# Hybrid decoder step on one core: the sample rows' index scores in four lumps instead of two, and TensorE's loops written out

## The chip, the cores and the metric

One core of one Trainium2 chip runs the whole kernel in one launch. The metric is the device time in microseconds, median of the runs. Engines are called as the profile calls them: PE (TensorE), PEld (its weight loads), DVE (VectorE), ACT (ScalarE), POOL (GpSimd), SP (SyncE, which here issues most DMAs).

## What is computed

Two decoder layers over 592 columns of tokens: 64 sample tokens (8 sequences of 8), 16 meta tokens and 512 prompt tokens, model width 1024. Layer 0 is sparse attention beside a gated delta rule, layer 1 a gated linear recurrence (HGRN2); each is followed by a squared-ReLU MLP of width 4096. What matters here:

```python
rel = relu(einsum('bqhd,bsd->bqhs', qi, ikf))            # 4 index heads
score = einsum('bqh,bqhs->bqs', wi * idx_scale, rel)     # one score per query and key
_, sel = top_k(score, k_sel)                             # the query attends to these keys alone
...
x = x + square(relu(norm(x) @ w_up)) @ w_down            # after every layer
```

For a sample sequence the keys are 256 from a paged cache and its 8 new ones.

## The kernel before, in words

Everything is kept with features on the 128 partitions and the 592 tokens along the free dimension. The weights (200 tiles of 128x1024 float32) come by DMA into a ring of four; ACT and DVE split each tile into a high and a low part (`act_w_hi`, L401; `dve_w_lo`, L405), and PE multiplies one tile per **unit** (`pe_unit`, L408; its matmuls are all L419): 8 slices of the contraction, three products each, two halves of 296 columns, so 48 matmuls a unit. A unit waits for its split weights (`w_lo`) and for its pair of PSUM banks (`bank_free`).

PE's program, in order: 24 units of layer 0's input projection, the attention (`pe_attention`), the delta rule, 8 units of output projection, the first MLP (`pe_ffn(0, ...)`, 64 units), 24 units of layer 1's input projection (`pe_odd`), the values, the recurrence, 8 units, the second MLP (`pe_ffn(1, ...)`, 64 units), the last norm. An MLP is four steps of 16 units: eight of the first matrix, eight of the second. In the kernel before PE executes step 0 from written-out code and steps 1 to 3 as a hardware loop (`nc.tensor.Fori`, L529), whose body has 768 matmuls; each matmul comes with a weight load. `pe_odd` loops in the same way over two times eight units (L444). A loop that runs n times jumps back n-1 times: twice in each MLP, once in `pe_odd`. ACT, DVE and SP have loops of their own for the same units.

The attention is a pipeline written out by hand over 19 pieces of work m: 16 prompt pieces (four 128-row tiles t = 1 to 4, four pairs of heads each, with 144, 272, 400 and 528 keys), two for the samples, one for the meta tokens. At step m each engine has, in its own order:

- PE (`pe_attention`, L1558): the logits of m+2 (L1417), the transposes of m (L1485, L1488), the values of m-1 (L1526, L1536), and after some steps a **lump** of the sample rows' index scores (`pe_sample_scores`, L1270). The logits of m+2 wait for DVE's maxima of m+1, the transposes for DVE's scaling of m.
- DVE (`dve_attention`, L1577): the scaling of m (L1464, L1467), the maxima of m+2 (L1443, L1446), one round of the samples' **choice** if there is one, a copy of the transposed head of m (L1511), and after some steps two weighted score heads (`dve_scores`, L1306 and L1308).
- ACT (`act_attention`, L1602): the exponentials of m+1 (L1455), the copies of the transposes (L1501), the output (L1544), and the relus of the sample scores (L1294).

The sample scores are four heads, two to a half. A half is 16 matmuls against the cached keys (L1280; the trace has two records for each) and two against the new ones (L1284). Its first lump also waits for the cache pages (`pages_in`, DMAs on SP's queue). `SCORES_PE` says after which steps PE has a lump, `SCORES_IN` after which ACT and DVE take two heads. The choice (`dve_choose`, L1311) finds each sample row's 50 best keys in eleven pieces: one to begin (L1319, L1323), six rounds of replace and maximum (L1326, L1328), three short ones (L1332 to L1341), and the last, which writes the mask (L1350 to L1354). When the maxima of the first sample piece are next (m = 14), what is left of the choice is done at once; then PE expands the mask to 128 rows (`pe_expand`, L1359) and DVE copies it (`dve_expand`, L1364).

Of the kernel before, what the change touches and what calls it, by code (L numbers as in the profile page):

```python
# [28 lines left out]
NS, QS = 8, 8  # L29
SAMP = NS * QS  # L30
# [6 lines left out]
PAST, PAGE = 256, 128  # L37
# [4 lines left out]
A_HEADS, KVH, HD = 8, 2, 64  # L42
# [15 lines left out]
Q0, K0, V0, Z0, IK0, AK0, IQ0, AQ0 = 0, 4, 8, 12, 16, 17, 18, 20  # L58
# [89 lines left out]
def hybrid_step(nc, x, consts, keep, at, w, wsmall, vecs, stconv, sdelta, shgrn, kvpages, ptab,  # L148
                y, krows, vrows, ikrows, convo_p, convo_s, delta_p, delta_s, hgrn_p, hgrn_s):
    ctx = ExitStack()  # L150
    with ctx:
# [3 lines left out]
        def sem(name):  # L155
            return ctx.enter_context(nc.semaphore(name))

        ps = ctx.enter_context(nc.psum_tensor("ps", [P, 8, 512], F32))
        def overlay(*parts):

            with ExitStack() as inner:
                return [inner.enter_context(nc.sbuf_tensor(*a)) for a in parts]
# [4 lines left out]
        x_lo, hid, _, wsp, x_hi = overlay(("x_lo", [P, KT, T], F32R), ("hid", [P, 2, GROUP, T], F32R),  # L167
                                          ("gap", [P, NARENA - NX - NSPLIT - 2 * GROUP * T], F32),
                                          ("wsp", [P, 2, 2, KT * P], F32R), ("x_hi", [P, KT, T], F32R))
# [17 lines left out]
        def region(a, *dims):  # L187
            n = int(np.prod(dims))
            assert a + n <= NARENA, (a, dims)
            v = arena[:, a:a + n]  # L190
            if len(dims) == 1:
                return v
            if len(dims) == 2:
                return v.rearrange("p (a b) -> p a b", a=dims[0])
            return v.rearrange("p (a b c) -> p a b c", a=dims[0], b=dims[1])
# [11 lines left out]
        proj = region(0, 24, T)  # L207
# [14 lines left out]
        def sg(name):  # L222
            if name not in S:
                S[name] = sem(name)
            return S[name]
# [182 lines left out]
        def pe_unit(base, per, i, j, x, first=None, free=False, ks=tuple(range(KT)), order=tuple(range(KT))):  # L408

            nc.tensor.wait_ge(w_lo, base + per * i + j + 1)  # L410
            m0 = base if base < Units.out_o else base - VUNITS
            nc.tensor.wait_ge(bank_free, m0 + 1 + per * i + j)
            wh, wl = wsp[:, j % 2, 0, :], wsp[:, j % 2, 1, :]
            for k in ks:
                if first:
                    first(k)
                for a, b in ((wh, x[0]), (wh, x[1]), (wl, x[0])):
                    for e in range(2):
                        mm = nc.tensor.matmul(ps[:, 2 * (j % 2) + e, 0:HALF], a[:, k * P:(k + 1) * P],  # L419
                                              b[:, k, e * HALF:(e + 1) * HALF],  # L420
                                              start=(k == order[0] and a is wh and b is x[0]),
                                              stop=(k == order[-1] and a is wl))
                if free and k < KT - 1:
                    mm.then_inc(sg("x_free"), 1)
            if ks[-1] == order[-1]:
                mm.then_inc(w_used, 1)

        X_SPLIT = (x_hi, x_lo)
        HID = (hid[:, 0], hid[:, 1])

        def x_tiles(n):

            return lambda k: nc.tensor.wait_ge(sg("x_split"), KT * n + k + 1)
# [5 lines left out]
        def pe_odd(u0, n):  # L439
            for j in range(GROUP):  # L440
                pe_unit(u0, GROUP, 0, j, X_SPLIT, x_tiles(n) if j == 0 else None)
                if j == 0:
                    pe_norm(2)
            with nc.tensor.Fori(1, 3) as i:  # L444
                for j in range(GROUP):
                    pe_unit(u0, GROUP, i, j, X_SPLIT)

# [69 lines left out]
        STEP, STEPS = 2 * GROUP, U_FFN // (2 * GROUP)  # L517

        def pe_ffn(n, u0):
            def step(i):  # L520
                for j in range(GROUP):
                    pe_unit(u0, STEP, i, j, X_SPLIT, x_tiles(3 * n + 3) if j == 0 and isinstance(i, int) else None)
                    if j == 0 and isinstance(i, int):
                        pe_norm(2 * n + 1)
                for j in range(GROUP, STEP):
                    pe_unit(u0, STEP, i, j, HID, (lambda k: nc.tensor.wait_ge(
                        sg("hid_split"), 4 * GROUP * n + GROUP * i + k + 1)) if j == GROUP else None)
            step(0)
            with nc.tensor.Fori(1, STEPS) as i:  # L529
                step(i)  # L530

        def act_ffn(n, u0, more=True):
# [734 lines left out]
                nc.tensor.matmul(ps[:, idx_bank(n), 0:W], proj[b:b + HD, IQ0 + hd // 2, COL0[t]:COL0[t] + R],  # L1267
                                 proj[b:b + HD, IK0, HEAD:HEAD + W], start=True, stop=True).then_inc(sg("idx_mm"), 1)

        def pe_sample_scores(half):  # L1270

            if half == 0:
                nc.tensor.wait_ge(sg("pages_in"), 16 * NS * NPG)
                nc.tensor.wait_ge(sg("sq_ready"), 3)
            else:
                nc.tensor.wait_ge(sg("idx_rel"), IDX_HEADS * (NT - 1) + 2)
            for s in range(NS):
                for e in range(2):
                    b = slice(HD * e, HD * (e + 1))
                    nc.tensor.matmul(ps[0:SAMP, 1 + 2 * e, 0:PAST], iqpad[b, half, s, :], pages[b, s, :, 1, :],  # L1280
                                     start=(s == 0), stop=(s == NS - 1))
            for e in range(2):
                b = slice(HD * e, HD * (e + 1))
                nc.tensor.matmul(ps[0:SAMP, 1 + 2 * e, PAST:PAST + SAMP], proj[b, IQ0 + half, 0:SAMP],  # L1284
                                 proj[b, IK0, 0:SAMP], start=True, stop=True).then_inc(sg("idx_mm"), 1)

        def act_scores(i, heads_=range(IDX_HEADS)):
            t, R, W = SEL[i]
# [264 lines left out]

        SCORES_PE, SCORES_IN = (1, 3), (2, 4)

        def pe_attention():  # L1558
            nc.tensor.wait_ge(bank_free, U_EVEN + 2)
# [17 lines left out]
        def dve_attention(link, choice):  # L1577
            nc.vector.wait_ge(sg("l2_done"), 8)
            for e in range(2):
                nc.vector.memset(pmT[e][0:SAMP], 0.0)  # L1580
            dve_att_max(0, link)
            dve_att_max(1, link)
            for m in range(N_MIX):
                dve_att_scale(m, link)
                if m + 2 < N_MIX:
                    if m + 2 == PAIRS:
                        for _ in choice:
                            pass
                        for a in range(2):
                            dve_expand(a, link)  # L1590
                    dve_att_max(m + 2, link)
                next(choice, None)
                dve_att_head(m)
                if m in SCORES_IN:
                    first = 2 * SCORES_IN.index(m)
                    dve_scores(NT - 1, link, [first, first + 1])
                    if first:
                        for _ in choice:
                            pass
                        choice = dve_choose(NT - 1, link)  # L1600
# [897 lines left out]
```

## Time and profile before

| | |
|---|---|
| runs of the kernel before | 1877.15, 1882.43, 1883.07 us; median 1882.43 |
| the profiled execution, its own time | 1884.89 us |
| its span, first to last instruction | 1883.1 us (1.8 us less) |
| PE busy | 1739.7 us, 92% of the span |
| DVE / ACT / POOL busy | 52% / 33% / 14% |
| mean granted clock of TensorE | 0.931 of 2.4 GHz |

The page of the profile gives shares of the whole span. The attention lies at 241 to 331 us, the two MLPs at 538 to 966 and 1430 to 1867 us. A timeline row reads: start and length in us, engine, line, operation, what it writes and reads, how many instructions were merged, and in brackets how long the engine had stood before it and what released it; "issue" there means that it waited for nothing that the profile shows. TensorE's clock has two levels, 2.4 GHz (1.00) and 1.2 GHz (0.50).

### The profile page before, as it was taken

How to read it: one execution, taken by the hardware profiler on the slowest of the kernel's cores; microseconds unless marked ns; L12 is line 12 of the kernel's file. 1: busy time of each engine (PE TensorE's matmuls, PEld its weight loads, DVE VectorE, ACT ScalarE, POOL GpSimd, SP SyncE). 2: the span in 40 equal slices, each digit the busy share in tenths (PEclk: the TensorE clock that was granted, in tenths of full speed). 3: DMA queues.
4: the chain of work that ended last, by engine and by line, in shares of the span. 5: the costliest groups of instructions: out<-in, count | busy, mean ns of one | idle time of the engine just before them, and what ended most of it. 6: DMA issues, size and time to landing. Idle time of an engine off the chain costs nothing.

```text
span 1883.1 us, 34479 instructions
## 1 busy us (share of the span) xinstructions
PE 1739.7 (92%) x14366; PEld 1636.9 (87%) x14366; DVE 974.8 (52%) x1584; ACT 624.4 (33%) x1088; POOL 263.9 (14%) x315
## 2 busy tenths in 40 slices
PE   6899978799899999999999999688789999999996
PEld 6888845798899999999999997566689999999896
DVE  6599857673554454544542232576445444344343
ACT  5234435242432121212322325666433212121121
POOL 1135300261110000000000000655211000000001
PEclk9999979797999999999999999677789999999998
DMA  7112220100322222222222221111122222222221
GB/s 213 35 57 68 99 60 2 45 3 1 118 77 81 79 79 79 81 86 78 75 72 87 81 78 67 41 56 49 59 68 79 79 80 88 81 68 79 69 79 52
DMA packets 37352, 133.06 MB, mean 71 GB/s; under 512 B 4832, under 2 KB 7856, under 8 KB 36704
## 3 DMA queue, kind: packets, MB, share of 16 engines
q1 hardware_dynamic: 35552, 122.11, 20.0%
q0 software_dynamic: 1088, 6.25, 0.9%
q8 instruction: 105, 1.72, 0.4%
q10 hardware_dynamic: 576, 2.73, 0.4%
q14 instruction: 31, 0.25, 0.0%
HBM read 119.90 MB, written 10.84 MB: 69 GB/s over the span
## 4 chain that ended last, share of the span: by engine, by line
PE 82%; DVE 10%; issue 3%; ACT 2%; DMA 1%; POOL 1%; SPq 1%; DVEq 0%; ACTq 0%; POOLq 0%
PE ps L419 64%; PE ps L1764 3%; PE ps L2178 1%; PE ps L2167 1%; DVE arena L1326 1%; DVE best L1328 1%; PE ps L909 1%; PE ps L932 1%; DMA h<-in_x 1%; DVE wsp L405 1%; PE ps L929 1%; DVE arena L698 1%; PE ps L2193 1%; PE ps L1280 1%; PE ps L2142 1%
## 5 line engine op out<-in xcount | busy, mean ns | idle before, releaser
L419 PE MATMUL ps<-x_hi,wsp 128*128 128x296 f32 x4096 | 746.6, 303 | 31.7 <-DVE wsp L405 14.8
L419 PEld LDWEIGHTS ps<-x_hi,wsp 128*128 128x128 f32 x4096 | 623.8, 191 | 40.3 <-DVE wsp L405 27.2
L401 ACT ACTIVATE wsp<-ring 128x1024 fp32r<-128x1024 f32 x200 | 212.0, 1060 | 889.8 <-PE ps L419 870.0
L419 PE MATMUL ps<-x_lo,wsp 128*128 128x296 f32 x2048 | 451.3, 302 | 4.2 <-issue 4.2
L419 PE MATMUL ps<-hid,wsp 128*128 128x296 f32 x3072 | 420.9, 299 | 0.0
L419 PEld LDWEIGHTS ps<-hid,wsp 128*128 128x128 f32 x3072 | 420.0, 188 | 0.0
L419 PEld LDWEIGHTS ps<-x_lo,wsp 128*128 128x128 f32 x2048 | 338.9, 192 | 4.8 <-issue 4.8
L405 DVE TENSOR_TENSOR wsp<-ring,wsp 128x1024 fp32r<-128x1024 f32 x200 | 246.8, 1235 | 55.9 <-ACT wsp L401 54.8
L501 DVE TENSOR_TENSOR arena<-ps,arena 128x592 f32<-128x592 f32 x64 | 49.5, 774 | 221.5 <-PE ps L419 221.5
L563 DVE TENSOR_SCALAR sq<-ps 128x592 f32<-128x592 f32 x64 | 49.5, 774 | 217.7 <-PE ps L419 217.7
L300 POOL TENSOR_TENSOR rn<-sq 128x592 f32<-128x592 f32 x4 | 6.9, 1734 | 847.1 <-ACT sq L282 847.1
L476 DVE TENSOR_TENSOR arena<-ps,arena 128x592 f32 x24 | 18.6, 774 | 107.7 <-PE ps L419 99.1
L541 ACT ACTIVATE hid<-sq 128x592 fp32r<-128x592 f32 x64 | 44.9, 701 | 32.3 <-DVE sq L565 32.3
L1764 PE MATMUL ps<-wsp,x_hi 128*128 128x512 f32 (+1 forms) x160 | 50.2, 394 | 1.1 <-DVE arena L476 1.1
L504 DVE TENSOR_TENSOR h<-h,arena 128x592 f32<-128x592 f32 x64 | 49.6, 776 | 2.2
L565 DVE TENSOR_TENSOR sq<-sq 128x592 f32<-128x592 f32 x64 | 49.6, 775 | 2.2
L577 DVE TENSOR_TENSOR hid<-sq,hid 128x592 fp32r<-128x592 f32 x64 | 49.1, 768 | 0.8 <-ACT hid L541 0.8
L303 POOL TENSOR_TENSOR rn<-rn,sq 128x592 f32<-128x592 f32 x20 | 34.5, 1724 | 96.5 <-ACT sq L282 96.5
L374 DVE SCALAR_TENSOR_TENSOR x_lo<-h,vec,x_hi 128x592 fp32r<-128x592 f32 x32 | 31.5, 1013 | 22.6 <-ACT x_hi L369 22.5
L2015 DVE TENSOR_TENSOR sq<-sq,arena 128x256 f32<-128x256 f32 (+2 forms) x38 | 25.8, 679 | 29.1 <-ACT sq L1893 23.6
L495 DVE TENSOR_TENSOR h<-h,ps 128x592 f32<-128x592 f32 x16 | 12.3, 769 | 54.2 <-PE ps L419 54.2
L1764 PEld LDWEIGHTS ps<-wsp,x_hi 128*128 128x128 f32 (+1 forms) x160 | 28.6, 180 | 9.5 <-issue 1.3
(361 smaller groups left out, 1959.9 us busy)
## 6 DMA issues: line engine op xcount, KB each, us to landing
ring<-in_w SPq DMA_DIRECT2D x200, 512.0 KB, 3.5
arena<-in_shgrn SPq DMA_DIRECT2D x8, 512.0 KB, 3.6
out_hgrn_s<-arena SPq DMA_DIRECT2D x8, 512.0 KB, 3.0
arena<-in_kvpages SPq DMA_DIRECT2D x16, 192.0 KB, 2.6
h<-in_x SPq DMA_DIRECT2D x4, 592.0 KB, 11.1
out_y<-xn SPq DMA_DIRECT2D x1, 2368.0 KB, 7.0
arena<-in_sdelta POOLq DMA_DIRECT2D x1, 2048.0 KB, 7.6
out_delta_s<-arena POOLq DMA_DIRECT2D x1, 2048.0 KB, 7.4
```

Source lines behind the costliest of these rows:

```text
L303: eng.tensor_tensor(rn[:, :], rn[:, :], sq[:, k % 2, :], ALU.add).then_inc(sg("norm_add"), 1)
L374: nc.vector.scalar_tensor_tensor(out=x_lo[:, k, :], in0=h[:, k, :], scalar=ln_scale(n, k), in1=x_hi[:, k, :].bitcast(F32), op0=ALU.mult, o ...
L401: nc.scalar.activation(wsp[:, j % 2, 0, :], ring[:, j % SLOTS, :], ACT.Copy).then_inc(w_hi, 1)
L405: nc.vector.tensor_tensor(wsp[:, j % 2, 1, :], ring[:, j % SLOTS, :], wsp[:, j % 2, 0, :].bitcast(F32), ALU.subtract).then_inc(w_lo, 1)
L419: mm = nc.tensor.matmul(ps[:, 2 * (j % 2) + e, 0:HALF], a[:, k * P:(k + 1) * P], b[:, k, e * HALF:(e + 1) * HALF], start=(k == order[0] an ...
L501: nc.vector.tensor_tensor(pairs(scaled[:, j % 2, :]), ps[:, 2 * (j % 2):2 * (j % 2) + 2, 0:HALF], pairs(rt), ALU.mult).then_inc(bank_free, 1)
L504: nc.vector.tensor_tensor(h[:, k, :], h[:, k, :], scaled[:, j % 2, :], ALU.add).then_inc(sg("h_new"), 1)
L541: nc.scalar.activation(hid[:, 0, j, :], sq[:, j % 2, :], ACT.Copy).then_inc(sg("hid_hi"), 1)
L563: nc.vector.tensor_scalar(pairs(sq[:, j % 2, :]), pr, 0.0, None, ALU.max).then_inc(bank_free, 1)
L565: nc.vector.tensor_tensor(sq[:, j % 2, :], sq[:, j % 2, :], sq[:, j % 2, :], ALU.mult)\
L577: nc.vector.tensor_tensor(hid[:, 1, j, :], sq[:, j % 2, :], hid[:, 0, j, :].bitcast(F32), ALU.subtract).then_inc(sg("hid_split"), 1)
L1764: mm = nc.tensor.matmul(ps[0:ROWS[t], v_bank(a, t), :], x[:, 2 * q + k, c], w_[:, 512 * k:512 * (k + 1)], start=(q == 0 and k == 0 and x i ...
```

## The change

The two `Fori` loops of PE become Python loops, so that all their instructions stand in the program one after the other. In the attention a half of the sample scores is cut in two lumps of four sequences each, after steps 1, 2, 4 and 5 (before: whole halves after 1 and 3); ACT and DVE take the heads after steps 3 and 6 (before 2 and 4), so that the choice starts two steps later; from step 10 on DVE does two of its pieces in a step.

```diff
-            with nc.tensor.Fori(1, 3) as i:
+            for i in range(1, 3):
                 for j in range(GROUP):
                     pe_unit(u0, GROUP, i, j, X_SPLIT)
...
-            step(0)
-            with nc.tensor.Fori(1, STEPS) as i:
+            for i in range(STEPS):
                 step(i)
...
-        def pe_sample_scores(half):
-
-            if half == 0:
+        def pe_sample_scores(part):
+            half, late = divmod(part, 2)
+            if part == 0:
                 nc.tensor.wait_ge(sg("pages_in"), 16 * NS * NPG)
                 nc.tensor.wait_ge(sg("sq_ready"), 3)
-            else:
+            if part == 2:
                 nc.tensor.wait_ge(sg("idx_rel"), IDX_HEADS * (NT - 1) + 2)
-            for s in range(NS):
+            for s in range(NS // 2 * late, NS // 2 * (late + 1)):
...
-            for e in range(2):
...
+            if late:
+                for e in range(2):
...
-        SCORES_PE, SCORES_IN = (1, 3), (2, 4)
+        SCORES_PE, SCORES_IN = (1, 2, 4, 5), (3, 6)
...
-                next(choice, None)
+                for _ in range(2 if m >= 10 else 1):
+                    next(choice, None)
                 dve_att_head(m)
```

On PE in the attention, before, from the values of step 0 to the logits of piece 6 (`64x256` are the cached keys, L1280, `64x64` the new ones):

```order
L1526 MATMUL ps<-xn,tokm 64x128 x2
L1536 MATMUL ps<-sq,tokm 64x128 x2
L1280 MATMUL ps<-arena 64x256 x16
L1284 MATMUL ps<-arena 64x64 x2
L1417 MATMUL ps<-arena 128x272 x2
L1485 MATMUL ps<-cst,sq 128x128
...
L1417 MATMUL ps<-arena 128x272 x2
...
L1280 MATMUL ps<-arena 64x256 x16
L1284 MATMUL ps<-arena 64x64 x2
L1417 MATMUL ps<-arena 128x272 x2
```

And in the changed kernel, the first two of its four lumps, in the same stretch (the line of the cached keys is L1279 there):

```order
L1536 MATMUL ps<-sq,tokm 64x128 x2
L1279 MATMUL ps<-arena 64x256 x8
L1417 MATMUL ps<-arena 128x272 x2
...
L1536 MATMUL ps<-sq,tokm 64x128 x2
L1279 MATMUL ps<-arena 64x256 x8
L1284 MATMUL ps<-arena 64x64 x2
L1417 MATMUL ps<-arena 128x272 x2
```

A half's 16 matmuls now have the logits, transposes and values of one step between their two halves.

On DVE at the end of the prompt pieces, before, from the last maxima of a prompt piece (step 13) to the copies of the expanded mask (step 14):

```order
L1446 TENSOR_SCALAR mx<-mx 128x2
L1335 TENSOR_SCALAR cnt<-cnt 64x1
L1336 SCALAR_TENSOR_TENSOR arena<-cst,arena 64x304
L1511 COPY sq<-ps 16x256
L1464 RECIPROCAL rsum<-rsum 128x2
L1467 TENSOR_SCALAR sq<-sq,rsum 128x528
L1467 TENSOR_SCALAR rn<-rn,rsum 128x528
L1339 SCALAR_TENSOR_TENSOR arena<-arena,cnt 64x304
L1341 TENSOR_TENSOR arena<-arena 64x304
...
L1354 TENSOR_TENSOR arena<-arena,cst 64x64
L1364 COPY arena<-ps 128x336 x2
```

And in the changed kernel:

```order
L1446 TENSOR_SCALAR mx<-mx 128x2
L1339 SCALAR_TENSOR_TENSOR arena<-arena,cnt 64x304
L1341 TENSOR_TENSOR arena<-arena 64x304
...
L1354 TENSOR_TENSOR arena<-arena,cst 64x64
L1511 COPY sq<-ps 16x256
L1464 RECIPROCAL rsum<-rsum 128x2
L1467 TENSOR_SCALAR sq<-sq,rsum 128x528
L1467 TENSOR_SCALAR rn<-rn,rsum 128x528
L1364 COPY arena<-ps 128x336 x2
```

The head copy and the scaling of step 14 have moved from ahead of the last pieces of the choice to behind them.

On PE at the end of the second MLP, before: the jump into the loop, its last units, and the jump back.

```order
L419 MATMUL ps<-hid,wsp 128x296 x384
L529 UNCONDITIONAL_BRANCH
...
L410 REGISTER_ALU
L419 MATMUL ps<-hid,wsp 128x296 x48
L529 REGISTER_ALU
L529 COMPARE_AND_BRANCH
L341 MATMUL ps<-rn,cst 128x296 x2
```

In the changed kernel the same place has `L419 MATMUL ps<-hid,wsp 128x296 x384` and then L341: no branch and no register instruction is left in PE's MLP code.

## Rows read from the trace of the kernel before

**Rows 1.** The page: TensorE's granted clock in 40 slices of the span.

```profile
PEclk9999979797999999999999999677789999999998
```

**Rows 2.** Waits of PE, whole span: line, releaser, us in total, times, longest.

```profile
PE ps L419 <- issue: 8.1, 4, 2.3
```

**Rows 3.** Chain of waits, MLPs and projection: start, length, what (xmatmuls).

```profile
546.27 419.84 PE ps L419 x3072
...
970.11 152.52 PE ps L419 x1104
...
1641.71 1.01 issue
1642.72 0.98 PE ps L419 x3
1643.71 1.81 issue
1645.52 106.70 PE ps L419 x765
```

**Rows 4.** Stretches, the second MLP's steps 2 and 3; columns in the first row.

```profile
core 0: us, PE busy (x) PEld busy (x) DVE busy (x) ACT busy (x) POOL busy (x), PEclk, DMA share, GB/s
...
1640.92:1752.24 111.32, 107.67 (x768) 107.07 (x768) 48.44 (x56) 22.60 (x24) 0.00 (x0) 0.97 0.24 77
1752.24:1864.38 112.14, 107.77 (x769) 107.54 (x770) 47.30 (x55) 26.44 (x30) 9.68 (x6) 0.97 0.16 53
```

**Rows 5.** DMA queues, 1638 to 1650 us: packets, MB, share of 16 engines.

```profile
q8 instruction: 3, 0.05, 1.6%
```

**Rows 6.** DMA queues of step 1 of the first MLP, 644.71 to 749.67 us.

```profile
q8 instruction: 6, 0.10, 0.4%
```

**Rows 7.** All DMA queues of its steps 2 and 3, 749.67 to 959.59 us.

```profile
q1 hardware_dynamic: 4464, 16.25, 23.5%
q14 instruction: 1, 0.01, 0.0%
```

**Rows 8.** Timeline of PE, 251 to 272 us: lumps, one step between.

```profile
251.95 6.18 PE L1280 MATMUL ps<-arena 64*64 64x256 f32 x32 [1.52 <-DMA arena<-in_kvpages]
...
263.68 5.36 PE L1280 MATMUL ps<-arena 64*64 64x256 f32 x32
...
269.08 0.73 PE L1417 MATMUL ps<-arena 64*128 64x272 f32 x4
...
271.14 0.73 PE L1417 MATMUL ps<-arena 64*128 64x272 f32 x4
```

**Rows 9.** Timeline of DVE, 258 to 316 us: waits, a step, the end.

```profile
258.95 0.44 DVE L1443 CUSTOM_DVE_ANT_0 arena<-ps,arena 128x272 f32<-128x272 f32 x1 [8.32 <-PE ps L1417]
...
262.36 0.43 DVE L1443 CUSTOM_DVE_ANT_0 sq<-ps,arena 128x272 f32<-128x272 f32 x1
...
264.17 0.63 DVE L1467 TENSOR_SCALAR arena<-arena,rsum 128x272 f32<-128x272 f32 x2
269.86 0.44 DVE L1443 CUSTOM_DVE_ANT_0 arena<-ps,arena 128x272 f32<-128x272 f32 x1 [5.05 <-PE ps L1417]
...
308.43 0.42 DVE L1511 COPY sq<-ps 16x256 f32<-16x256 f32 x1
...
309.49 0.49 DVE L1467 TENSOR_SCALAR rn<-rn,rsum 128x528 f32<-128x528 f32 x1
...
311.32 0.22 DVE L1354 TENSOR_TENSOR arena<-arena,cst 64x64 f32<-64x64 f32 x1
...
316.08 0.51 DVE L1443 CUSTOM_DVE_ANT_0 arena<-ps,arena 128x336 f32<-128x336 f32 x1 [1.21 <-PE ps L1427]
```

**Rows 10.** Stretches of the attention, columns as in rows 4.

```profile
277.50:308.30 30.80, 23.87 (x232) 16.74 (x228) 28.39 (x91) 18.58 (x55) 0.00 (x0) 1.00 0.01 2
308.30:311.70 3.40, 0.15 (x5) 0.05 (x1) 3.00 (x11) 1.72 (x6) 0.00 (x0) 1.00 0.00 0
311.70:318.50 6.80, 6.80 (x38) 4.08 (x40) 2.36 (x8) 0.20 (x1) 0.00 (x0) 0.50 0.00 0
```

More of the change, by code:

```diff
@@ L521, in step @@
                 for j in range(GROUP):
-                    pe_unit(u0, STEP, i, j, X_SPLIT, x_tiles(3 * n + 3) if j == 0 and isinstance(i, int) else None)
-                    if j == 0 and isinstance(i, int):
+                    pe_unit(u0, STEP, i, j, X_SPLIT, x_tiles(3 * n + 3) if i == 0 and j == 0 else None)
+                    if i == 0 and j == 0:
                         pe_norm(2 * n + 1)
@@ L1281, in pe_sample_scores @@
                                      start=(s == 0), stop=(s == NS - 1))
-            for e in range(2):
-                b = slice(HD * e, HD * (e + 1))
-                nc.tensor.matmul(ps[0:SAMP, 1 + 2 * e, PAST:PAST + SAMP], proj[b, IQ0 + half, 0:SAMP],
-                                 proj[b, IK0, 0:SAMP], start=True, stop=True).then_inc(sg("idx_mm"), 1)
+            if late:
+                for e in range(2):
+                    b = slice(HD * e, HD * (e + 1))
+                    nc.tensor.matmul(ps[0:SAMP, 1 + 2 * e, PAST:PAST + SAMP], proj[b, IQ0 + half, 0:SAMP],
+                                     proj[b, IK0, 0:SAMP], start=True, stop=True).then_inc(sg("idx_mm"), 1)
         def act_scores(i, heads_=range(IDX_HEADS)):
```

## The prediction

> **What bounds the kernel now.** I first read the granted clock on the page: 9 in most slices, 6 to 8 only in the stretches of many small matmuls, the attention (the 7s early on) and the recurrence [rows 1]. The kernel is PE's: busy 92% of the span. So I asked next what PE waits for in the MLPs. In the whole span the unit matmuls (L419) stand four times for "issue", 8.1 us together [rows 2]. The chain of waits says where. The whole first MLP, after its first unit, is one piece of 3072 matmuls in 419.84 us, 136.7 ns each, with no gap [rows 3]. The second has two breaks, and both lie where PE jumps back in its loop, at 1641 and 1753 us. At the first, PE ends a step, waits, runs three matmuls, waits 1.81 us more, and then needs 106.70 us for the other 765, which at 136.7 ns would be 104.6 [rows 3]. The steps that begin with the breaks last 111.32 and 112.14 us, and the granted clock in them is 0.97 [rows 4]; 768 matmuls at 136.7 ns are 104.96.
>
> What PE waits for there is read from the DMA queues. In the 12 us around the first jump back, three instruction packets come [rows 5]; step 1 of the first MLP needed six for all its 105 us [rows 6]; and steps 2 and 3 of the first MLP needed none on that queue: it is missing from their list [rows 7]. So a loop of the first MLP is run again from what is already on the chip, and the same loop of the second MLP is fetched anew at each jump back. Since the two loops have the same body, I take the difference to be where their code happens to lie.
>
> The attention is bound otherwise. DVE stands for 8.32 us behind the first lump of sample scores and 5.05 us behind the second [rows 9]; from 277.5 to 308.3 us it is busy 28.39 of 30.80 us, PE 23.87 [rows 10], so there DVE sets the pace. At the end, PE has to expand the mask: from the mask's last write at 311.32+0.22 to the first sample maximum at 316.08 are 4.54 us [rows 9], in which TensorE is at its lower level, 0.50 [rows 10].
>
> **The change, part by part.**
>
> *The second MLP's loop written out.* It removes both jumps back. The loss: 111.32 + 112.14 - 2 x 104.96 = 13.5 us [rows 3, 4]. About two thirds are waits for code, the rest matmuls at the lower clock after them. In their place stands straight code, 6 packets a step. What that costs the trace does show: step 1 of the first MLP is fetched as straight code [rows 6] and lies inside the piece without a gap [rows 3], as do the steps that fetched nothing. **Term: -13.5.** The waits I take as certain to recur; were the clock not to fall behind them in some executions, the loss that goes would be two thirds, some 9 us, the small end.
>
> The Trainium skill ("Runtime: NRT & Kernel Launch", "Instruction fetch mechanics") says that a taken branch whose target lies outside the pages held forces a fetch before execution goes on. By the rule taken alone all five jumps back would stall; two did in this trace [rows 3], so the sum goes by those two.
>
> *The other two loops.* The first MLP's two jumps cost nothing now [rows 3], so nothing is gained; the fetches that come back there (two steps, 12 packets) are hidden as in step 1. In layer 1's projection 1104 matmuls take 152.52 us, 1.6 more than at 136.7 ns [rows 3]; were all of it the one jump, 1.6 is the most to gain. I take 0: no "issue" wait there is among the four of rows 2, which are those of the second MLP (two at each jump). **Term: 0**, between -1.6 and 0. The register instructions that go with the loop stood beside running matmuls: 0.
>
> *Four lumps instead of two.* A lump delays the next logits on PE, for which DVE's maxima wait; with them wait DVE's head copy, scaling and score heads, queued behind. A step's own work on PE, logits to logits, is 271.14 - 269.08 = 2.06 us [rows 8]; on DVE, maxima to the end of the scaling, 264.17 + 0.63 - 262.36 = 2.44 [rows 9]. So a step hides about 0.4 us of a lump and no more. A whole lump took 6.18 and 5.36 us [rows 8], a half one is 3.1 or 2.7. Now: 8.32 + 5.05 = 13.4 us of waits. Then: the first half lump still waits for the pages (1.52 us [rows 8]), so 8.32 - 3.1 = 5.2; the second 3.1 - 0.4 = 2.7; the third and fourth 2.7 - 0.4 = 2.3 each; together 12.5. The score heads move two steps later and cost DVE and ACT the same there. That is 0.9 less; I take half of it, since PE's own work of a step is longer where the clock is low, and hides less. **Term: -0.5**, between -2 (the step hides twice as much of each lump) and +1 (it hides nothing).
>
> *The choice.* DVE does the same eleven pieces, two a step from step 10. What is moved is the order at the end: the last two pieces now precede the head copy of step 13 and the scaling of step 14, which take 308.43 to 309.49+0.49, 1.55 us [rows 9]. These then lie beside PE's expansion, where DVE stands now (4.54 us less two copies). **Term: -1.5.** If PE keeps its upper clock there, the stretch at 0.50, 6.80 us of work [rows 10], takes up to 3.4 less: low end -5.
>
> *Moved past.* No DMA changes its queue or place; the pages are asked for as before, and the wait of POOL and all that follows the attention only come earlier.
>
> **Sum:** -13.5 + 0 - 0.5 - 1.5 = -15.5. On the profiled execution's own 1884.89 us that is 1869.4. It was 2.5 slower than the median of the runs shown, 1882.43, so against that I say **1867 us**. 0.3% (5.6 us) is about what a measurement of this kernel can tell from no change.
>
> **The rivals.**
>
> 1. *The clock falls in the doubled steps.* In 277.5 to 308.3 PE stood 6.9 of 30.8 us and the clock stayed at 1.00 [rows 10]. Steps 10 to 13 now get a second piece of about 0.8 us on DVE (the last two took 1.55, 309.98 to 311.54 [rows 9]), and PE waits that much longer in each. If the clock falls, PE's work of a step, 23.87/8 = 3.0 us, becomes 6, over the step's 3.85 + 0.8 = 4.65 of DVE: up to +1.3 a step, so about +5 over four; the -2.0 of the attention turns to +3. That gives 1882.4 - 13.5 + 3 = 1872. For it: TensorE did fall to 0.50 after PE had waited at the end of the choice [rows 10]. Against: with 0.86 us of waiting a step it did not fall at all, and a doubled step adds no more than as much again. The Trainium skill ("TensorE: Matmul & The Clock Gate", "HAM oscillation") warns that bursts with waits between them throttle again each time; the trace agrees at 311.7 us [rows 10], and by the rule the price is that of this rival. Chance 0.12.
>
> 2. *The breaks are not the jumps'.* If the two waits belong to a stretch of code or to another transfer at that moment, they stay, and only the attention's 2.0 are gained: 1880. For it: the first MLP's identical jumps cost nothing. Against: both breaks follow a jump to within three matmuls, with extra fetches. Chance 0.06.
>
> 3. *Slower: straight code outruns its fetching.* PE reads its whole MLPs and projection from memory, 42 packets (6 for each of six written-out steps, 3 for each of two half ones). A packet lasts 0.004 x 16 x 105 / 6 = 1.1 us [rows 6]. If PE stood for each, +46 us, 1913; it becomes slower than before from 15.5/42 = 0.37 us a packet. Against it: step 1 of the first MLP, six packets, no gap [rows 3, 6]. Chance 0.03.
>
> 4. *Every jump back hid a loss.* If all five jumps cost what the two did, 6.75 each, the gain is 33.8 + 2.0 and the time 1847. That is the skill's rule of the branch, above. Against: 3072 matmuls in one piece over two jumps [rows 3]. Chance 0.02.
>
> **How the numbers follow.** Forecast 0.77, rivals 0.12, 0.06, 0.03, 0.02. Faster by over 0.3%: forecast, rivals 1 and 4, 0.91. Within 0.3%: rival 2, 0.06. Slower: rival 3, 0.03. The range: the low end takes the attention at -5 and 2.5 us for the spread between executions (1882.4 - 13.5 - 5 - 2.5 = 1861); the high end takes rival 1 and a loop gain cut to 12, with the same spread (1882.4 - 12 + 3 + 2.5 = 1876); the forecast with a loop gain of 9 alone, 1882.4 - 9 - 2 + 2.5 = 1874, lies inside. Rivals 2, 3 and 4 are left out, 0.11.
>
> **What the changed profile would show.** Right: four MLP steps of 104.8 to 105 us each in the second MLP, "issue" gone from the waits of L419, clock 1.00 from 1430 us to its end, and six instruction packets in each step of both MLPs. In the attention: four DVE waits behind lumps of some 5.2, 2.7, 2.3 and 2.3 us, no piece of the choice at step 14, and less than 3.1 us from the end of the scaling of step 14 to the first sample maximum. Wrong: a gap anywhere inside the second MLP; gaps at every packet; or PE at 0.50 between steps 10 and 13. The attention could also be wrong by its waits: if the four add up to over 15 us, the lumps were better whole.

## The result, and the profile after

The changed kernel takes 1860.82 us (median of 7 runs, 1856.35 to 1869.91) where the kernel before, beside it, takes 1880.64 (7 runs, 1877.15 to 1883.07). The ratio is 0.9893, with the interval 0.9872 to 0.9913: faster by 19.8 us. The forecast was a gain of 15.5; the time lies 0.2 us under the low end of the range, 1861. All times are medians of fast runs; one slow run of the experiment with the lumps alone, 2422 us at a mean clock of 0.639, is left out.

The profiled execution of after took 1856.35 us, the fastest of its seven runs, and that of before 1884.89, slower than all seven timed beside it. So the 28.5 us between the two profiles overstate the gain, and sizes are taken from the timed runs where they can be. First the page of after, to be read beside [rows 1]: its span, PE's busy time, the granted clock and the instruction queue.

```profile
span 1854.5 us, 34299 instructions
...
PE 1725.1 (93%) x14366; PEld 1624.1 (88%) x14366; DVE 975.9 (53%) x1584; ACT 624.6 (34%) x1088; POOL 265.4 (14%) x315
...
PEclk9999979798999999999999999677779999999998
...
q8 instruction: 114, 1.87, 0.4%
```

The row of digits hardly differs from that of before: two steps at 0.97 do not show in tenths. What changed is in finer views. The chain of waits of after, beside [rows 3]:

```profile
534.48 419.84 PE ps L419 x3072
...
958.32 151.00 PE ps L419 x1104
...
1422.52 413.29 PE ps L419 x3024
```

The second MLP is now one piece like the first: 3024 matmuls in 413.29 us, 136.7 ns each. Its steps 1 to 3, as stretches, beside [rows 4], and then the instruction queue in step 1, beside [rows 6]:

```profile
core 0: us, PE busy (x) PEld busy (x) DVE busy (x) ACT busy (x) POOL busy (x), PEclk, DMA share, GB/s
1520.90:1625.86 104.96, 104.96 (x771) 104.96 (x770) 48.46 (x56) 22.60 (x24) 0.00 (x0) 1.00 0.25 81
1625.86:1730.82 104.96, 104.96 (x771) 104.96 (x770) 48.47 (x56) 22.60 (x24) 0.00 (x0) 1.00 0.25 81
1730.82:1835.60 104.78, 104.78 (x769) 104.78 (x768) 47.33 (x55) 26.44 (x30) 9.69 (x6) 1.00 0.17 56
```

```profile
q8 instruction: 6, 0.10, 0.4%
```

No "issue" wait of L419 is left in the list of PE's waits [rows 2]. In the attention, DVE's four waits behind the lumps, beside the two in [rows 9] (timeline of DVE):

```profile
255.73 0.44 DVE L1443 CUSTOM_DVE_ANT_0 arena<-ps,arena 128x272 f32<-128x272 f32 x1 [4.97 <-PE ps L1417]
...
259.55 0.44 DVE L1443 CUSTOM_DVE_ANT_0 sq<-ps,arena 128x272 f32<-128x272 f32 x1 [1.50 <-PE ps L1417]
...
267.28 0.44 DVE L1443 CUSTOM_DVE_ANT_0 arena<-ps,arena 128x272 f32<-128x272 f32 x1 [1.74 <-PE ps L1417]
...
271.76 0.57 DVE L1443 CUSTOM_DVE_ANT_0 sq<-ps,arena 128x400 f32<-128x400 f32 x1 [2.02 <-PE ps L1417]
```

And the end of the choice, beside the last four rows of [rows 9]. The mask is written (L1354) ahead of the head copy of step 13 and the scaling of step 14; DVE then stands 0.18 us before its copies of the mask and 0.50 before the first sample maximum.

```profile
305.77 0.22 DVE L1354 TENSOR_TENSOR arena<-arena,cst 64x64 f32<-64x64 f32 x1
306.03 0.41 DVE L1511 COPY sq<-ps 16x256 f32<-16x256 f32 x1
...
307.09 0.49 DVE L1467 TENSOR_SCALAR rn<-rn,rsum 128x528 f32<-128x528 f32 x1
307.76 1.14 DVE L1364 COPY arena<-ps 128x336 f32<-128x336 f32 x2 [0.18 <-PE ps L1359]
309.40 0.51 DVE L1443 CUSTOM_DVE_ANT_0 arena<-ps,arena 128x336 f32<-128x336 f32 x1 [0.50 <-PE ps L1427]
```

Where the time went, by stages, in us, from the profiles of before, after, the first and the second experiment below, and a second run of after. A stage is cut at rows of the timelines: the attention runs from DVE's first maxima to the end of ACT's last copy, the delta rule from there to the first unit of the output projection, and so on.

| stage | before | after | after again | loops alone | attention alone |
|---|---|---|---|---|---|
| attention | 88.5 | 80.5 | 82.8 | 87.2 | 82.9 |
| delta rule | 150.9 | 147.0 | 148.2 | 149.9 | 149.9 |
| output projection, first MLP, layer 1's projection | 640.7 | 639.2 | 639.2 | 640.7 | 639.2 |
| values, recurrence | 251.8 | 249.6 | 250.9 | 250.6 | 250.4 |
| output projection, second MLP, last norm | 509.0 | 495.9 | 494.5 | 495.2 | 508.4 |

Two stages carry the gain: the last, by 13.1 to 14.5 us, as forecast, and the attention, by 5.7 to 8.0 against this one profile of before, where 2.0 was forecast. The attention's length in a single profile holds luck, though. Its code of before stands unchanged in four more kernels below, with 87.2 us (the loops alone), 87.2 (the loop moved), 87.3 (the shift put further ahead) and 84.1 (the breaks put into the first MLP). In the last, PE did not have to wait for the cache pages, and the clock rose 2.3 us into the first lump, which took 4.78 us for 6.18 before [rows 8].

### The profile page after: what moved, and what is told of

Read it like the earlier page. It is cut to its first block, busy times and chain, and to the rows that moved or that the text cites. A ratio compares the mean times of both kernels' runs of the same rounds, so it can differ in the third digit from the quotient of the medians.

```text
span 1854.5 us, 34299 instructions
## 1 busy us (share of the span) xinstructions
PE 1725.1 (93%) x14366; PEld 1624.1 (88%) x14366; DVE 975.9 (53%) x1584; ACT 624.6 (34%) x1088; POOL 265.4 (14%) x315
## 3 DMA queue, kind: packets, MB, share of 16 engines
q8 instruction: 114, 1.87, 0.4%
## 4 chain that ended last, share of the span: by engine, by line
PE 82%; DVE 10%; issue 3%; ACT 2%; DMA 1%; POOL 1%; SPq 1%; DVEq 0%; ACTq 0%; POOLq 0%
PE ps L419 64%; PE ps L1765 3%; PE ps L2179 1%; DVE arena L1326 1%; PE ps L2168 1%; DVE best L1328 1%; PE ps L908 1%; DMA h<-in_x 1%; PE ps L931 1%; DVE wsp L405 1%; PE ps L928 1%; DVE arena L697 1%; PE ps L2194 1%; PE ps L2143 1%; PE ps L987 1%
## 5 line engine op out<-in xcount | busy, mean ns | idle before, releaser
L419 PE MATMUL ps<-x_hi,wsp 128*128 128x296 f32 x4096 | 743.3, 302 | 25.9 <-DVE wsp L405 14.5
L419 PEld LDWEIGHTS ps<-x_hi,wsp 128*128 128x128 f32 x4096 | 618.8, 190 | 34.9 <-DVE wsp L405 27.0
L419 PE MATMUL ps<-x_lo,wsp 128*128 128x296 f32 x2048 | 447.6, 300 | 0.0
L419 PE MATMUL ps<-hid,wsp 128*128 128x296 f32 x3072 | 421.1, 299 | 0.0
L419 PEld LDWEIGHTS ps<-hid,wsp 128*128 128x128 f32 x3072 | 420.3, 189 | 0.0
L419 PEld LDWEIGHTS ps<-x_lo,wsp 128*128 128x128 f32 x2048 | 336.8, 191 | 0.0
```

## The experiments

**Theory and rival.** The theory: a jump back costs time or not, depending on where the loop's code lies; the second MLP's loop alone is worth its 13.5 us, and the attention gains more than forecast for a reason of its own. The rival: the attention is worth 2, and written-out loops gain something beyond the second MLP. First the two halves of the change, each alone.

**Loops alone.** The kernel before, with PE's three loops written out.

```diff
-            with nc.tensor.Fori(1, 3) as i:
+            for i in range(1, 3):
...
-            step(0)
-            with nc.tensor.Fori(1, STEPS) as i:
+            for i in range(STEPS):
```

> The kernel before with PE's three loops written out and its attention untouched. Theory A (the two jumps back in the second MLP are all that the loops cost): the second MLP's steps 2 and 3 take 105.0 us each instead of 111.3 and 112.1, everything else stays, and the time is 13.5 us under the kernel before, ratio 0.993. Rival B (most of the gain is the attention's and the loops give only the waits back, about 9 us): ratio 0.995. Rival C (all five jumps cost something that the trace hides): over 20 us, ratio under 0.989. The attention must last 88 to 89 us, as before, with the second lump again in part at the lower clock.

1868.56 us beside 1882.58: ratio 0.9921 [0.9901, 0.9941], a gain of 14.0 where the term was 13.5. Steps 2 and 3 of the second MLP there, columns as above:

```profile
1637.04:1742.00 104.96, 104.96 (x770) 104.96 (x769) 48.46 (x56) 22.60 (x24) 0.00 (x0) 1.00 0.25 81
1742.00:1846.96 104.96, 104.96 (x769) 104.95 (x768) 47.31 (x55) 26.45 (x30) 9.69 (x6) 1.00 0.17 56
```

Layer 1's projection still takes what it took in [rows 3] (152.53 us for its 1104 matmuls), though its loop is written out.

**Attention alone.** The changed attention, with the three loops kept.

```diff
-        SCORES_PE, SCORES_IN = (1, 3), (2, 4)
+        SCORES_PE, SCORES_IN = (1, 2, 4, 5), (3, 6)
...
-                next(choice, None)
+                for _ in range(2 if m >= 10 else 1):
+                    next(choice, None)
```

> The changed kernel with PE's three loops put back as they were before: the attention's edits alone. Theory A (the attention gives about 6 us, because half lumps are run at the upper clock and cost 1.8 us each, where I had priced 2.7): attention 80 to 82 us instead of 88.5, time 6 to 8 us under the kernel before, ratio 0.996. Rival B (the attention gives the 2 us that were forecast, the rest of the surplus was a lucky phase of the clock in the later stages): attention 86 us or more, ratio 0.999. In both, the second MLP has its two breaks again, 111 to 112 us for steps 2 and 3.

1874.65 us: 0.9956 [0.9941, 0.9971], a gain of 7.9. Its attention takes 82.9 us, a little more than the 80 to 82 expected. Steps 2 and 3 of the second MLP keep their breaks:

```profile
1631.53:1742.31 110.78, 106.66 (x768) 106.18 (x768) 48.46 (x56) 22.61 (x24) 0.00 (x0) 0.98 0.23 77
1742.31:1854.19 111.88, 107.72 (x769) 107.47 (x770) 47.32 (x55) 26.43 (x30) 9.69 (x6) 0.97 0.16 53
```

Its projection of layer 1 takes 151.00 us with the loop in it. So the 1.5 us there come neither with the loop nor go with it. The two halves together make 21.9, against 19.8 for the whole; the intervals (2.8 to 3.9 us to either side) cover the difference.

**The loop moved.** The kernel before, loops kept, with 128 waits on PE for a semaphore that was reached long ago, ahead of the recurrence, and so ahead of the second MLP's code. The built program holds them in pairs, as 64 instructions.

```diff
+            for _ in range(128):
+                pe.wait_ge(const_in, 16)
```

> The kernel before, loops and attention untouched, with 128 waits on a semaphore that has long been reached put into PE's program ahead of the recurrence, where PE waits anyway: they move the code of the second MLP's loop by half a 16 KB instruction packet. Theory A (whether a jump back is free depends on where the loop's code lies against the packets): the two breaks vanish with the loop still there, steps 2 and 3 take 105.0 us, no instruction packet on PE's queue in them, and the time is 13 us under the kernel before, ratio 0.993. Rival B (the second MLP's jumps are slow for another reason, such as a transfer at that time): breaks as before, 111 to 112 us, ratio 1.000.

1868.38 us: 0.9927 [0.9902, 0.9953], a gain of 14.2, as much as writing the loops out. Steps 2 and 3 of the second MLP, and all the DMA queues in them:

```profile
1635.51:1740.25 104.74, 104.74 (x770) 104.74 (x769) 48.46 (x56) 22.61 (x24) 0.00 (x0) 1.00 0.24 80
1740.25:1845.00 104.75, 104.75 (x769) 104.74 (x768) 47.32 (x55) 26.43 (x30) 9.65 (x6) 1.00 0.17 55
```

```profile
q1 hardware_dynamic: 3888, 14.16, 20.4%
q14 instruction: 1, 0.01, 0.0%
```

The breaks are gone, and so is the instruction queue (q8): the loop is run again from what is on the chip. Counted over PE's program in packets of 256 instructions, the second MLP's loop began at place 189 of a packet before and begins at 253 here; the first MLP's began at 31. The traces show the differences between these places; where a packet begins is taken from the count alone. An instruction packet is 16.4 KB (1.87 MB in 114, above). The Trainium skill ("Runtime: NRT & Kernel Launch", "Instruction fetch mechanics") gives blocks of 16 KiB and 256 instructions, and the trace agrees: a step of 1578 instructions is 6.2 such blocks, and takes six packets [rows 6].

**The shift put further ahead.** The same 128 waits ahead of the first output projection, so that both MLPs move.

```diff
+            for _ in range(128):
+                nc.tensor.wait_ge(const_in, 16)
```

> The kernel before, loops and attention untouched, with the 128 waits put ahead of the first output projection, where PE stands for DVE: both MLPs' loops move by half a packet. Theory A (a jump back is free or not by where the loop's code lies): the breaks move to the first MLP, whose steps 2 and 3 take 111 to 112 us, and leave the second, whose steps take 105.0; the time is that of the kernel before, ratio 1.000 to 1.003 (the waits themselves may cost a few us there). Rival B (the first MLP's loop is free wherever it lies): no break anywhere, ratio 0.993 to 0.996.

1873.9 us: 0.995 [0.9933, 0.9967]. Theory A had the breaks move to the first MLP; they are nowhere, and the ratio is the one that rival B named. Its chain of waits, and PE's wait where the inserted instructions stand:

```profile
545.96 419.84 PE ps L419 x3072
...
1436.02 413.29 PE ps L419 x3024
```

```profile
PE ps L1169 <- issue: 5.0, 1, 5.0
```

The expectation was built on 128 instructions, and there were 64, so the first MLP's loop came to place 95, not to that of the breaks. Of the 5.0 us in the row above not all are lost, since PE waits at this spot for ACT and DVE anyway: in the chain the projection's first unit goes on 15.19 us after the delta rule's last L1020 (470.13 to 485.32), and 12.30 us after it in the kernel with the loop moved. That is 2.9 more, so 13.5 - 2.9 = 10.6 were to be gained; measured are 8.7, with an interval from 6.2 to 12.6. So this run adds a place without a break; whether the first MLP's loop would break at place 189 is left to the next.

**The breaks put into the first MLP.** 316 waits, 158 instructions, at the same spot: the first MLP's loop then begins at place 189, the second's at 91.

```diff
+            for _ in range(316):
+                nc.tensor.wait_ge(const_in, 16)
```

> The kernel before, loops and attention untouched, with waits that are long satisfied put ahead of the first output projection: 158 instructions, so that the loop of the first MLP begins where that of the second began in the kernel before (place 189 of the 256 instructions of a packet, counted over PE's program), and that of the second at place 91, near one that was free (95). Theory A (the place alone decides): the breaks are now in the first MLP, whose steps 2 and 3 take 111 to 112 us, and the second MLP's steps take 105.0; the time is the kernel before's and some 7 us that the extra instructions cost there (64 cost about 3), ratio 1.002 to 1.005. Rival B (the first MLP's loop is free for another reason than its place): no breaks, ratio 0.995 to 0.998.

1895.17 us beside 1882.13: 1.0074 [1.0056, 1.0092], slower by 13.0. Steps 2 and 3 of the first MLP and step 2 of the second; the instruction queue at the first jump back, 758 to 770 us; and PE's waits:

```profile
760.49:871.94 111.45, 107.39 (x768) 106.93 (x768) 48.46 (x57) 22.61 (x25) 0.00 (x0) 0.97 0.24 77
871.94:984.35 112.41, 107.96 (x770) 107.75 (x771) 58.05 (x63) 32.26 (x38) 8.97 (x7) 0.97 0.22 71
1666.29:1771.03 104.74, 104.74 (x770) 104.74 (x769) 48.45 (x56) 22.62 (x24) 0.00 (x0) 1.00 0.24 80
```

```profile
q8 instruction: 3, 0.05, 1.8%
```

```profile
PE ps L1169 <- issue: 15.1, 1, 15.1
...
PE ps L419 <- issue: 6.9, 3, 2.5
```

The first MLP has the breaks now, of the same size as those of [rows 4] (111.45 and 112.41 us, the same three packets as in [rows 5]), and the second runs free. PE stands 15.1 us where the inserted instructions are; by the chain, as above, 13.0 of them are lost (25.32 us for 12.30), about twice the 7 expected, and the ratio is above the 1.002 to 1.005 expected. The sum fits: 13.0 for the waits and 13.9 lost in the first MLP, less the 13.5 no longer lost in the second, is 13.4; measured 13.0.

**The lumps alone.** The changed kernel with one piece of the choice a step.

```diff
-                for _ in range(2 if m >= 10 else 1):
-                    next(choice, None)
+                next(choice, None)
```

> The changed kernel with one piece of the choice a step throughout: four lumps and later heads, but at step 14 four pieces of the choice are left and done at once ahead of the mask. Theory A (the lumps alone give the most of the attention's gain, 4 us of waits, and the choice's doubled pieces 2 us or more at the end): attention 83 to 85 us, ratio to the kernel before 0.991 to 0.992. Rival B (the gain is in the choice's end alone): attention 88 us, ratio 0.993.

1863.73 us: 0.9892 [0.9863, 0.9921]. Its attention takes 85.8 us, 1.4 less than with the loops alone and between what theory A (83 to 85) and rival B (88) named; DVE's waits for PE in the attention, up to the expansion of the mask, are 13.2 us in sum, against 16.1. Part of this is lost again at the end: the choice starts two steps later here without catching up, and PE stands 5.28 us for the mask, where it stands 3.25 with the loops alone.

**The choice alone.** The loops written out, whole lumps, and two pieces of the choice from step 10.

```diff
-                next(choice, None)
+                for _ in range(2 if m >= 10 else 1):
+                    next(choice, None)
```

> The kernel before with PE's loops written out and two pieces of the choice a step from step 10, but its two whole lumps after steps 1 and 3. Theory A (most of the attention's gain is at the choice's end: the mask is written ahead of the head copy and the scaling, and PE, which no longer stands before the expansion, keeps its upper clock there): attention 82 to 84 us against 87.2 with the loops alone, time 1864 us. Rival B (the half lumps are what matters): attention 86 us or more, time 1867 us.

1863.13 us: 0.989 [0.9874, 0.9907]. Its attention takes 83.5 us, 3.7 less than with the loops alone, where the term gave this edit 1.5. Of the 3.7, 2.4 lie between the first maxima over 528 keys and the first sample maximum (292.00 to 312.36 us here, 292.35 to 315.14 with the loops alone). The expansion of the mask on PE and the clock around it, first with the loops alone (the end in the old order), then with the choice moved:

```profile
310.75 2.57 PE L1358 MATMUL ps<-arena,cst 64*128 64x336 f32 x4 [3.25 <-DVE arena L1353]
```

```profile
309.70:316.50 6.80, 5.75 (x32) 3.46 (x33) 3.02 (x12) 0.00 (x0) 0.00 (x0) 0.50 0.00 0
```

```profile
309.85 1.40 PE L1358 MATMUL ps<-arena,cst 64*128 64x336 f32 x4
```

```profile
303.40:306.80 3.40, 3.40 (x24) 2.56 (x23) 3.10 (x13) 1.95 (x5) 0.00 (x0) 0.50 0.00 0
306.80:327.20 20.40, 19.17 (x267) 14.70 (x264) 12.71 (x45) 11.53 (x37) 0.55 (x1) 1.00 0.01 2
```

```profile
305.42 0.22 DVE L1353 TENSOR_TENSOR arena<-arena,cst 64x64 f32<-64x64 f32 x1
...
310.72 1.14 DVE L1363 COPY arena<-ps 128x336 f32<-128x336 f32 x2
```

In the old order PE stands 3.25 us for the mask and then expands it at 0.50, in 2.57 us. With the choice moved, the mask (L1353) is there at 305.42+0.22, while PE still has other work; the stretch at 0.50 ends before the expansion, which takes 1.40, and DVE's copies follow without a wait. The same is so in every profile of this case: the expansion takes 2.57 or 2.58 us at 0.50 in the seven that end in the old order, and 1.36 to 1.40 at 1.00 in the six that end in the new one.

**The changed kernel again**, beside the last two.

> The changed kernel once more, for a second profile and for times on the same chip as the others of this group. Theory A (the loops give 14 us, the attention 6 to 8): ratio 0.988 to 0.990, the span of the profile 1857 to 1862 us, attention 80 to 82 us. Rival B (its first profile, the fastest of seven runs, showed attention and later stages luckier than usual): attention over 83 us.

1862.09 us: 0.9887 [0.987, 0.9905]. Its attention takes 82.8 us, between theory A (80 to 82) and rival B (over 83).

**Eight lumps** of two sequences, after steps 1 to 8, with the choice begun later and two or three pieces a step.

```diff
-        SCORES_PE, SCORES_IN = (1, 2, 4, 5), (3, 6)
+        SCORES_PE, SCORES_IN = (1, 2, 3, 4, 5, 6, 7, 8), (4, 8)
...
-                for _ in range(2 if m >= 10 else 1):
+                for _ in range(3 if m == 12 else 2):
```

> The changed kernel with eight lumps of two sequences each, after steps 1 to 8, the heads taken after steps 4 and 8, the choice from step 9 on in two pieces a step and three at step 12. Theory A (a step of PE hides about 0.4 us of a lump, so eight lumps hide twice what four do): 1.5 to 2 us less in the attention than the changed kernel, 78 to 79 us. Rival B (what counts is that DVE has enough to do while PE catches up; with the choice squeezed into five steps PE stands longer in each and falls to its lower clock): attention 81 us or more, no gain over the changed kernel.

1861.11 us: 0.9884 [0.9864, 0.9905], not to be told from the changed kernel; the attention takes 81.3 us, as rival B had it. Six waits behind lumps remain there, of 3.58, 1.01, 0.40, 2.44, 0.78 and 0.65 us: 8.9 in place of 10.2. Cutting finer has little left to give.

**Most of the lumps' work left out**, once with whole lumps and the old choice, once in the changed kernel: what is the lumps' work worth in either?

```diff
+                if s not in (0, NS - 1):
+                    continue
```

> PE's loops written out and the attention of the kernel before, but the sample scores leave out six of the eight sequences against the cached keys: a whole lump has 8 records instead of 32. It measures what the two whole lumps cost. Theory A (a lump is hidden by 0.4 us a step and costs its length, half of it at the lower clock): 24 records fewer in each lump, 5.1 and 3.9 us at the levels seen, so 8 to 9 us less in the attention than with the loops alone (87.2 us): 78 to 79 us. Rival B (the lumps fill waits that would be there without them): under 5 us less.

> The changed kernel with the same six of eight sequences left out: a half lump has 4 records instead of 16. It measures what the four half lumps cost. Theory A (half lumps at the upper clock cost 1.4 us each for 12 records, the first 2.6 at the lower clock): 5 to 6 us less in the attention than the changed kernel (80.5 and 82.8 in its two profiles): 76 to 77 us. Rival B (half lumps are hidden almost wholly): 80 us or more.

Whole lumps: 1860.42 us, 0.9893 [0.9877, 0.991]; the attention is 80.4 us, 6.8 less than with the loops alone, where theory A had 8 to 9. Four lumps: 1855.86, 0.9867 [0.9851, 0.9884]; the attention is 75.8, 4.7 less than after and 7.0 less than after again, close to theory A's 5 to 6. So the cut itself takes little of the lumps' cost away, some 1 us; this is a small difference between profiles that differ by 2.3 us for the same kernel, and no more than an indication.

## Why the prediction was right, and where it was not

**The second MLP's loop, -13.5: right, and the mechanism shown.** The loops alone gave 14.0. The break comes with a jump back and goes with the place of the code: moving the loop takes it away with the loop still there (0.9927), and moving the other loop to place 189 brings it there. Rival 2, that the breaks belong to a stretch of code or a passing transfer, falls by this. The Trainium skill's rule ("Runtime: NRT & Kernel Launch", "Instruction fetch mechanics"), by which a taken branch to a target outside a window of two pages waits for it, is too strong for these runs: of loops of the same 1578 instructions, those at places 31, 91, 95 and 253 ran again without a break, and only those at 189 did not. So at least a whole pass of 6.2 blocks can be held, and rival 4 falls too. Which other places are bad, and why 189 is, five places do not settle.

**The other two loops, 0: right.** With all loops out, the first MLP's chain is still 419.84 us. The 1.5 us in layer 1's projection, which the bounds took as the most to gain from its loop, are another thing: they are gone in the attention alone, which keeps the loop, and stay in the loops alone, which has none. They are the clock: here are the first 3.4 us of the projection, before and then after, columns as in the steps of the MLP.

```profile
970.40:973.80 3.40, 3.40 (x16) 3.40 (x15) 1.23 (x2) 1.57 (x6) 0.00 (x0) 0.51 0.01 2
```

```profile
958.30:961.70 3.40, 3.40 (x27) 3.40 (x27) 1.29 (x2) 1.82 (x6) 0.00 (x0) 1.00 0.01 2
```

Before, TensorE ran there at its lower level and had 16 records where after had 27. The six profiles with 152.5 us in the projection all have this fall, the seven with 151.0 do not, and kernels with the loop and without it are among both.

**Straight code: right.** Six packets a step and no gap, in both MLPs; rival 3 falls.

**The attention, -2.0: this step failed, by its size.** It gained 7.9 alone (5.5 to 11.1 by the interval), and 4.3 to 5.6 of them lie inside the attention's own stage (82.9, for 87.2 with the loops alone and 88.5 before). Both of its terms were too small, and in both a row from the lower clock was read as the price of the work.

The larger error, by the profiles, is the choice's end, sized at -1.5. Its condition for the low end, "If PE keeps its upper clock there", is what came: the expansion takes 1.40 us, not 2.58, with the choice alone and in the changed kernel, and the choice alone shortened the attention by 3.7. From the end of the scaling of step 14 to the first sample maximum are now 309.40 - 307.58 = 1.82 us, where less than 3.1 was named.

The smaller one is "A whole lump took 6.18 and 5.36 us, a half one is 3.1 or 2.7". Here are the lumps' matmuls by themselves, in stretches cut where the clock changes, of before (the first lump, then the second; columns in the first row):

```profile
core 0: us, PE busy (x) PEld busy (x), PEclk, DMA share, GB/s
251.90:257.06 5.16, 5.11 (x24) 2.81 (x26) 0.50 0.00 0
257.06:258.00 0.94, 0.94 (x10) 0.41 (x6) 1.00 0.00 0
...
263.68:267.30 3.62, 3.62 (x18) 2.12 (x20) 0.53 0.00 0
267.30:268.90 1.60, 1.60 (x16) 0.84 (x12) 1.00 0.00 0
```

And the four lumps of after:

```profile
251.10:254.70 3.60, 3.57 (x16) 1.69 (x16) 0.50 0.00 0
256.79:258.57 1.78, 1.78 (x16) 1.03 (x16) 1.00 0.00 0
264.60:266.50 1.90, 1.87 (x16) 1.03 (x16) 1.00 0.00 0
268.70:270.60 1.90, 1.82 (x16) 1.03 (x16) 1.00 0.00 0
```

In the first lump of before 24 records take 5.11 us at 0.50 and ten take 0.94 at 1.00; the second, too, ran half its records low. Of the half lumps, 16 records each, the first takes 3.57 us at 0.50, the other three 1.78 to 1.87 at 1.00, a third less than half of 5.36. So the four waits make 10.2 us where 12.5 was worked out. The lumps alone shortened the attention by 1.4, where 0.5 was taken.

That the attention's term was too small, the timed runs show, and how the lower clock entered both rows, the profiles show. How the surplus splits between the two edits is less firm. The timed runs do not tell them apart (lumps alone 0.9892, choice alone 0.989, both 0.9893 and 0.9887), and the 1.4 and 3.7 are differences of single profiles, in which the same attention code varied from 84.1 to 88.5.

That the time lies under the range is in part luck. The forecast started from 1882.4, the median of the three runs then known; the seven have 1880.64, which is 1.8 of the 6.2 us between 1867 and 1860.82. The rest is gain that was not forecast; the loop's term, 14.0 for 13.5, has 0.5 of it, and the attention the greater part.

The signs named ahead: steps of 104.8 to 105 us, no "issue" at L419, clock 1.00, six packets, and no piece of the choice at step 14, all so. The four waits were 4.97, 1.50, 1.74 and 2.02 for 5.2, 2.7, 2.3 and 2.3. One sign of error did come: PE fell to 0.50 between steps 10 and 13, as rival 1 had it; the six profiles with doubled pieces all have such a fall there, the seven without have none. Stretches of after, columns as in the steps of the MLP:

```profile
292.80:296.20 3.40, 3.40 (x25) 2.68 (x24) 3.16 (x12) 1.11 (x4) 0.00 (x0) 0.50 0.00 0
303.00:306.30 3.30, 3.30 (x24) 2.91 (x24) 3.03 (x12) 1.08 (x2) 0.00 (x0) 0.50 0.00 0
```

But DVE, which sets the pace there, is busy 3.16 of 3.40 us and 3.03 of 3.30 in them: the slower PE still kept ahead of it. Only behind the second did DVE stand, the 0.18 and 0.50 us shown above; after again has neither wait. Rival 1 had the mechanism and the wrong price: 0.7 us where it had 5. The Trainium skill ("TensorE: Matmul & The Clock Gate", "HAM oscillation") warns that bursts of matmuls with waits between them fall back to the lower clock; the trace agrees that falls come in the doubled steps, and shows that they cost 0.7 us here.

**What stays open.** 19.8 less the 13.5 of the loop and the 5.7 to 8.0 of the attention leaves about nothing. In single profiles the delta rule is 1 to 4 us shorter than before, and the recurrence 1 to 2; after and after again differ there by as much as 1.3. Before's profile was also slow among its runs. I take these, like the 1.5 us of layer 1's projection, for clock falls that come at another moment: the mean granted clock of the delta rule is 0.83 in before, 0.86 in after and 0.85 in after again. What moves the falls, no run was made to tell.

## What to carry to other kernels

Where a loop of many packets stalls at its jump back, look at the instruction queue there: packets at the jump mean that the code is fetched again, and moving the code or writing it out are then worth the same. Before a duration is halved or moved, cut its row by the granted clock; a row that spans both levels has two prices, and which one the moved work meets can be the larger part of the forecast. A result that is ready while the next engine still works is worth more than its own length where, as here, that engine otherwise waits and then runs at the lower clock. And before a stage is compared between two profiles, look how far it varies between profiles of the same code.

## What the runs showed of the hardware

- A loop of 1578 instructions on PE is run again from the chip or fetched anew depending on where its code lies: at place 189 of 256, in either MLP, it lost 5.8 to 7.5 us a jump back (steps of 110.78 to 112.41 us for 104.96), at 31, 91, 95 and 253 nothing.
- Waits on PE for a semaphore that is already reached are not free: PE stood 5.0 us with 64 such instructions and 15.1 with 158, so 107 ns for each further one; 2.9 and 13.0 us of this delayed what followed. Where PE waited for other engines anyway, ahead of the recurrence, 64 showed no cost.
- The same 16 matmul records took 3.57 us at 0.50 and 1.78 at 1.00.
